# A software pipeline re-timed: convolution normalised three steps ahead of the output projection, rank products later in a step, late weight chunks split ahead of the scaling

### Which function is being tuned?

```python
conv = conv_group(u, dw_w, dw_b, ln_g, ln_b)     # GLU, depthwise conv, LayerNorm, swish
h = h + concat([attn, conv]) @ w_out             # 2048 tokens x 1024, w_out 1024 x 1024
hn = rms_norm(h, norm2_g)
logits = hn @ router_w + router_b                # 32 experts
top_val, top_idx = lax.top_k(logits, 4)
gates = softmax(top_val)
h = h + moe(hn, top_idx, gates)                  # its down bias is added while routing

def layer_norm(x, g, b):
    mu = mean(x); var = mean(square(x - mu))
    return (x - mu) * rsqrt(var + LN_EPS) * g + b
```

### What was edited?

Lags are counted anew: the output projection moves from lag 6 to lag 3 behind the mean, so the convolution is centred at lag 1, scaled at 2 and multiplied by its sigmoid at 3 (before: 1, 3 and 5), with everything behind the projection keeping its distance from it. On TensorE the rank products come behind the transposes and the variance instead of ahead of them. VectorE's order in a step becomes swish, split, early weight chunks, ranks, centring, bias sum, scaling, residual, picks, row norm, gate weights, late weight chunks; ScalarE's becomes split, turned copy, gate copy, convolution root, convolution square, sigmoid, weight chunks, row square and root, exponentials. The chunks of w_out are split in steps 1 to 3 instead of 1 to 5. The convolution root waits for the centring of the next tile instead of the mean two tiles on, and the variance no longer waits for a centring.

```diff
--- before.py
+++ after.py
@@ -1054,7 +1054,11 @@
         x = a["x"][0]
         w_attn = a["w_out"][0, 0:ATTN].rearrange("(g i d) n -> g i d n", g=N_KV, d=HEAD)
         w_conv = a["w_out"][0, ATTN:].rearrange("(c p) n -> c p n", p=P)
-        W_STEPS = [[], [0], [1, 2], [3, 4], [5, 6], [7]]
+        LATE = {1: [0], 2: [1, 2, 3]}
+        EARLY = {3: [4, 5, 6, 7]}
+        POOLED = {2: [1], 3: [3, 5, 7]}
+        COPIED = {1: [0], 2: [2, 4, 6]}
+        SPLIT_END = 3
 
         b_low = slice(2 * EXPERTS, 3 * EXPERTS)
         b_raw = x_t[0]
@@ -1068,9 +1072,9 @@
 
             return tile.unsqueeze(1).to_broadcast([P, CC, P])
 
-        def weights_at(t):
-
-            return W_STEPS[t] if isinstance(t, int) and t < len(W_STEPS) else []
+        def weights_at(t, steps):
+
+            return steps.get(t, []) if isinstance(t, int) else []
 
         sources = (((k.qT, 0), slice(0, GROUP)), ((k.conv, META), slice(GROUP, KD)))
         with nc.Block() as block:
@@ -1101,7 +1105,7 @@
                     sp.wait_ge(h2b_ready, t + 1)
                     sp.dma_start(k.out[0, ds(t * P, P), :], h2b[par][:, :]).then_inc(h2b_stored[par], 16)
 
-                pipeline(sp, TILES, [(9, store_h2), (7, store_hn), (5, load)])
+                pipeline(sp, TILES, [(6, store_h2), (4, store_hn), (2, load)])
                 for s in range(2):
                     sp.wait_ge(hn_stored[s], 16 * (TILES // 2))
                     sp.wait_ge(h2b_stored[s], 16 * (TILES // 2))
@@ -1124,11 +1128,10 @@
                             tile_entry[par][:, j, :], None).then_inc(scattered[par], 16)
 
                 def weight_low(t, par, m):
-                    for kk in weights_at(t):
-                        if kk % 2 == 1:
-                            pool.wait_ge(w_high_odd, kk // 2 + 1)
-                            pool.tensor_tensor(w_low[:, kk, :], w_raw[kk][:, :],
-                                               w_high[:, kk, :].bitcast(F32), ALU.subtract).then_inc(w_low_odd, 1)
+                    for kk in weights_at(t, POOLED):
+                        pool.wait_ge(w_high_odd, kk // 2 + 1)
+                        pool.tensor_tensor(w_low[:, kk, :], w_raw[kk][:, :],
+                                           w_high[:, kk, :].bitcast(F32), ALU.subtract).then_inc(w_low_odd, 1)
 
                 def shift_rows(t, par, m):
                     pool.wait_ge(sigmoid_ready, t + 1)
@@ -1138,7 +1141,7 @@
                     ins.then_inc(shifted, 1)
 
                 pool.wait_ge(ln_loaded, 32)
-                unrolled(pool, TILES, [(4, shift_rows), (9, scatter), (0, weight_low)])
+                unrolled(pool, TILES, [(0, weight_low), (2, shift_rows), (6, scatter)])
                 for s in range(2):
                     pool.wait_ge(scattered[s], 16 * TOP * (TILES // 2))
 
@@ -1194,9 +1197,9 @@
                     act.wait_ge(var_ready, t + 1)
 
                     if isinstance(t, int):
-                        act.wait_ge(mean_ready, min(t + 3, TILES))
+                        act.wait_ge(centred, min(t + 2, TILES))
                     else:
-                        act.wait_ge(mean_ready, t + 3)
+                        act.wait_ge(centred, t + 2)
                     wait(act, scaled, t - 1)
                     nc.scalar.activation(deviation[par][:, :], mv_ps[:, P:2 * P], ACT.Sqrt, scale=1.0 / CONV,
                                          bias=k.eps[:, 1:2]).then_inc(deviation_ready, 1)
@@ -1206,19 +1209,19 @@
                     wait(act, swished, t - 1)
                     if isinstance(t, int) and t == 0:
                         act.wait_ge(ln_loaded, 32)
-                    for c in range(CC):
+                    for c in reversed(range(CC)):
                         ins = nc.scalar.activation(sig[par][:, c, :], z(t, c), ACT.Sigmoid, scale=gain[:, c:c + 1],
                                                    bias=shift[:, c:c + 1])
                     ins.then_inc(sigmoid_ready, 1)
 
                 def weight_high(t, par, m):
-                    for kk in weights_at(t):
-                        if kk % 2 == 0:
-                            act.wait_ge(w_loaded[kk], 32 if kk < GROUP else 16)
-                            nc.scalar.activation(w_high[:, kk, :], w_raw[kk][:, :], ACT.Copy).then_inc(w_high_ready, 1)
-
-                pipeline(act, TILES, [(9, copy_gates), (3, root_conv), (8, copy_turned), (6, split_high), (7, square),
-                                      (8, exponentials), (1, square_conv), (4, sigmoid_conv), (0, weight_high)])
+                    for kk in weights_at(t, COPIED):
+                        act.wait_ge(w_loaded[kk], 32 if kk < GROUP else 16)
+                        nc.scalar.activation(w_high[:, kk, :], w_raw[kk][:, :], ACT.Copy).then_inc(w_high_ready, 1)
+
+                pipeline(act, TILES, [(3, split_high), (5, copy_turned), (6, copy_gates), (2, root_conv),
+                                      (1, square_conv), (2, sigmoid_conv), (0, weight_high), (4, square),
+                                      (5, exponentials)])
 
             @block.tensor
             def _(pe):
@@ -1297,16 +1300,14 @@
 
                 def variance(t, par, m):
                     pe.wait_ge(squared, t + 1)
-
-                    pe.wait_ge(centred, min(t + 2, TILES))
                     wait(pe, deviation_ready, t)
                     for c in range(CC):
                         mm = nc.tensor.matmul(mv_ps[:, P:2 * P], ones[:, :], side[par][:, c, :], start=c == 0,
                                               stop=c == CC - 1)
                     mm.then_inc(var_ready, 1)
 
-                unrolled(pe, TILES, [(6, project_left), (8, ranks), (7, turn), (8, biases), (2, variance), (0, mean),
-                                     (6, project_right), (7, router)])
+                unrolled(pe, TILES, [(3, project_left), (4, turn), (1, variance), (5, ranks), (0, mean), (5, biases),
+                                     (3, project_right), (4, router)])
 
             @block.vector
             def _(dve):
@@ -1428,8 +1429,14 @@
                     dve.wait_ge(shifted, t + 1)
                     nc.vector.tensor_tensor(z(t), z(t), sig[par][:, :, :], ALU.mult).then_inc(swished, 1)
 
-                def weight_parts(t, par, m):
-                    for kk in weights_at(t):
+                def weight_late(t, par, m):
+                    weight_parts(t, LATE)
+
+                def weight_early(t, par, m):
+                    weight_parts(t, EARLY)
+
+                def weight_parts(t, steps):
+                    for kk in weights_at(t, steps):
                         if kk % 2 == 1:
                             dve.wait_ge(w_loaded[kk], 32 if kk < GROUP else 16)
                             nc.vector.tensor_copy(w_high[:, kk, :], w_raw[kk][:, :]).then_inc(w_high_odd, 1)
@@ -1437,16 +1444,16 @@
                             dve.wait_ge(w_high_ready, kk // 2 + 1)
                             nc.vector.tensor_tensor(w_low[:, kk, :], w_raw[kk][:, :],
                                                     w_high[:, kk, :].bitcast(F32), ALU.subtract).then_inc(w_low_even, 1)
-                    if isinstance(t, int) and t == len(W_STEPS) - 1:
+                    if isinstance(t, int) and t == SPLIT_END and steps is EARLY:
                         dve.wait_ge(b_loaded, 48)
                         nc.vector.tensor_copy(b_parts[:, :], b_raw[0:3 * EXPERTS, :]).then_inc(w_high_odd, 1)
                         dve.wait_ge(w_high_odd, KD // 2 + 1)
                         nc.vector.tensor_tensor(b_parts[b_low, :], b_raw[b_low, :], b_parts[b_low, :].bitcast(F32),
                                                 ALU.subtract).then_inc(bias_split, 1)
 
-                pipeline(dve, TILES, [(9, put_rows), (9, add_biases), (6, split_low), (7, residual), (1, centre),
-                                      (8, pick_top), (7, norm_rows), (8, weigh_top), (3, scale_conv), (5, swish),
-                                      (0, weight_parts)])
+                pipeline(dve, TILES, [(3, swish), (3, split_low), (0, weight_early), (6, put_rows), (1, centre),
+                                      (6, add_biases), (2, scale_conv), (4, residual), (5, pick_top),
+                                      (4, norm_rows), (5, weigh_top), (0, weight_late)])
 
 
 def plan(k):
```

### What does the profiler show before the change?

The page is one execution under the profiler, slowest core; times in us unless marked ns, Lnnn a source line. Parts: engine busy times, 40 slices in busy tenths (PEclk is TensorE's granted clock), DMA queues, the critical chain, the costliest instruction groups (busy, mean ns, idle before and its releaser), DMA issues.

```text
span 3572.2 us, 61467 instructions
## 1 busy us (share of the span) xinstructions
PE 3444.2 (96%) x22018; PEld 3063.9 (86%) x22018; DVE 2285.4 (64%) x3068; ACT 1628.6 (46%) x2336; POOL 859.0 (24%) x817
## 2 busy tenths in 40 slices
PE   8999989979949999999999999999999999999998
PEld 6777766668838999999999999899999999999997
DVE  2389988657755555555556666566666676676775
ACT  2222269856623333343444444444444454454454
POOL 0000034324422222222222232212222322322222
PEclk9999989989969999999999999999999999999999
DMA  3000000032224555555556666566667667667666
GB/s 114 24 18 24 1 25 0 1 101 101 96 87 152 165 165 160 166 169 170 172 180 184 187 192 194 176 212 211 212 199 236 215 214 237 215 214 233 216 217 192
DMA packets 385384, 539.82 MB, mean 151 GB/s; under 512 B 22386, under 2 KB 288627, under 8 KB 385236
## 3 DMA queue, kind: packets, MB, share of 16 engines
q1 hardware_dynamic: 356516, 454.56, 38.6%
q0 software_dynamic: 25712, 82.50, 10.0%
q10 hardware_dynamic: 3040, 1.14, 0.2%
HBM read 478.74 MB, written 59.38 MB: 151 GB/s over the span
## 4 chain that ended last, share of the span: by engine, by line
PE 69%; DMA 0%; issue 0%; DVE 0%; ACT 0%; POOLq 0%; POOL 0%; ACTq 0%
PE experts_gu_ps L1887 15%; PE experts_gu_ps L1886 15%; PE experts_gu_ps L1888 15%; PE experts_dn_ps L1902 8%; PE experts_dn_ps L1900 8%; PE experts_dn_ps L1901 8%; PE experts_xt_ps L1865 2%; DMA experts_xs<-hn_rows,experts_index 0%; DMA experts_index<-slot_list 0%; DVE experts_wl L1934 0%; ACT experts_wh L1801 0%; POOL experts_xs L1738 0%; POOLq L1594 0%; POOLq L1602 0%; DVE experts_xl L1942 0%
## 5 line engine op out<-in xcount | busy, mean ns | idle before, releaser
L1886 PE MATMUL experts_gu_ps<-experts_xh,experts_wh 128*128 128x256 f32 (+12 forms) x4096 | 1185.7, 289 | 4.6 <-issue 3.0
L1887 PE MATMUL experts_gu_ps<-experts_xl,experts_wh 128*128 128x256 f32 (+12 forms) x4096 | 1186.3, 290 | 0.0
L1888 PE MATMUL experts_gu_ps<-experts_xh,experts_wl 128*128 128x256 f32 (+12 forms) x4096 | 1185.5, 289 | 0.0
L1934 DVE TENSOR_TENSOR experts_wl<-experts_raw,experts_wh 128x2048 fp32r<-128x2048 f32 x388 | 1012.1, 2616 | 193.4 <-ACT experts_wh L1801 193.4
L1886 PEld LDWEIGHTS experts_gu_ps<-experts_xh,experts_wh 128*128 128x128 f32 x4096 | 779.9, 190 | 6.6 <-issue 5.4
L1887 PEld LDWEIGHTS experts_gu_ps<-experts_xl,experts_wh 128*128 128x128 f32 x4096 | 780.2, 190 | 1.2
L1888 PEld LDWEIGHTS experts_gu_ps<-experts_xh,experts_wl 128*128 128x128 f32 x4096 | 779.8, 190 | 0.0
L1801 ACT ACTIVATE experts_wh<-experts_raw 128x2048 fp32r<-128x2048 f32 x388 | 740.3, 1908 | 9.7 <-DMA experts_raw<-in_w_gate_up 9.5
L1968 DVE TENSOR_SCALAR experts_g_act<-experts_gu_ps,bias_gu 128x256 f32<-128x256 f32 (+1 forms) x256 | 137.9, 539 | 633.0 <-PE experts_gu_ps L1888 633.0
L1830 ACT ACTIVATE experts_sg<-experts_g_act 128x256 f32<-128x256 f32 (+1 forms) x256 | 118.3, 462 | 860.0 <-DVE experts_g_act L1968 860.0
L1900 PE MATMUL experts_dn_ps<-experts_wh,experts_ah 128*128 128x512 f32 x1232 | 491.4, 399 | 0.0
(11 more groups left out here) (248 smaller groups left out, 3820.4 us busy)
## 6 DMA issues: line engine op xcount, KB each, us to landing
experts_raw<-in_w_gate_up SPq DMA_DIRECT2D x520, 512.0 KB, 4.4
experts_raw<-in_w_down SPq DMA_DIRECT2D x256, 512.0 KB, 4.7
project_x_rows<-in_x SPq DMA_DIRECT2D x16, 512.0 KB, 3.6
route_x_t<-in_x SPq DMA_DIRECT2D x16, 512.0 KB, 4.1
hn_rows<-route_hn SPq DMA_DIRECT2D x16, 512.0 KB, 2.9
out<-route_h2b SPq DMA_DIRECT2D x16, 512.0 KB, 2.6
project_w_in<-in_w_in SPq DMA_DIRECT2D x8, 896.0 KB, 8.8
hn_rows<-attend_zeros SPq DMA_DIRECT2D x3, 512.0 KB
```

Of the source, the lines that this page charges most:

```text
L1886: nc.tensor.matmul(o, h[:, kk, at], xh[:, kk, 0:width], start=kk == 0, stop=False)
L1887: nc.tensor.matmul(o, h[:, kk, at], xl[:, kk, 0:width], start=False, stop=False)
L1888: mm = nc.tensor.matmul(o, lo[:, kk, at], xh[:, kk, 0:width], start=False, stop=kk == KD - 1)
L1934: nc.vector.tensor_tensor(wl[c % 3][:, ks, :], raw[(2 * c + part) % 3][:, :, :], wh[c % 3][:, ks, :].bitcast(F32), ALU.subtract) \
```

### How fast was the old version?

| | |
|---|---|
| median of 3 runs | 3571.49 us (3569.51 to 3578.12) |
| profiled execution | 3573.76 us, span 3572.2 us |
| TensorE busy over the span | 3444.2 us (96%) |
| VectorE / ScalarE / GpSimd busy | 2285.4 us (64%) / 1628.6 us (46%) / 859.0 us (24%) |
| first and last start of an output projection matmul | 753.5 us, 1006.0 us |

### What was expected?

TensorE bound the routing steps before; a VectorE and ScalarE ring of 18.0 us against 16.56 was to bind them after. Sum: -8.5 + 5 - 1 + 19 = +14.5 us, or 3586 us, range 3565 to 3602.

### Faster or slower?

The kernel now needs 0.73% more time.

| | before | changed |
|---|---|---|
| median | 3570.89 us (4 runs) | 3598.56 us (4 runs, 3593.58 to 3601.94) |
| ratio, 95% interval | | 1.0073 [1.0057, 1.0089] |
| profiled execution / span | 3573.76 / 3572.2 us | 3601.94 / 3600.3 us |
| TensorE busy over the span | 3444.2 us | 3449.6 us |

The kernel became 27.7 us slower. The first fence has the lines of the kernel after that answer to the earlier trace rows: the last low chunk and the first projection, from the timeline. "..." marks lines left out.

What follows compares the result with a forecast made beforehand.

Steps and rivals of the forecast that it cites:

- the head: Before the first projection: two fewer normalised tiles in front put it near 745 instead of 753.48, a gain of 8.5 us.
- the tail: Later rank products were to return about 1 us of waits, entered as -1 in the sum.
- the ring: Routing stage's steady steps: one closed chain of VectorE and ScalarE tasks, 18.0 us against 16.56, losing 19 us.
- 8.4 on VectorE: VectorE's part of the ring: 7.5 us in the trace plus about 0.9 for the centring and a reciprocal.
- 9.4 on ScalarE: ScalarE's part of the ring: about 8.1 us plus a 1.28 us table load for the row root behind the sigmoid.
- handovers: Passing work between engines within the ring, put at 0.2 us a step.
- The 19 us: Loss in the routing stage over 13 full steps, from a ring of 18.0 us against 16.56.
- Moved products: Three means and two variances, about 1 us each, fall from idle time into busy steps and take back 5 us.

### Why was the prediction right, and where it was too small?

The prediction said: slower, 3586 us, in a range of 3565 to 3602; because a ring of VectorE and ScalarE tasks of about 18.0 us would take the place of TensorE's 16.56 us as the length of a step. Measured were 3598.56 us, 27.7 more than before, ratio 1.0073 [1.0057, 1.0089]. Direction and mechanism held; the forecast of +14.5 us was about half of the loss. In the two profiled executions the loss was 28.1 us, 13.6 more than forecast: 8.1 of them lie in the experts stage, for which the sum had no term, 3.2 between the first and the last residual of the stage `route` (24 forecast, 27.2 measured), and 2.7 in the head, which gained less; the tail gave back 0.4 more. This is where its terms stood.

- **The main cause: the ring.** In the changed kernel two steps take 36.99 us, 18.5 us each, against 16.4 before, with no engine full: of 220 us in the middle of the stage TensorE is busy 203, VectorE 156, ScalarE 139. TensorE's bias products wait 17.5 us for ScalarE's gate copy. Edits inside the ring showed it. ScalarE's copy of the turned rows made twice, 1.05 us more in the ring, made steps at full clock 1.05 to 1.08 us longer, though ScalarE is idle for a third of the time (the kernel took 3620.49 us, 22 more; by an estimate about 15 of them are the copies, the rest lies where TensorE's clock fell). One table load of 1.28 us less a step, with an identity in place of the row root, brought it to 3578.62. VectorE's swish moved ahead of the gate weights, so that the split no longer waits behind them, brought it to 3579.05, with nothing computed less. Each of the last two gives back 19 to 20 us, about 16 of them between the first and last residual. An attempt that failed belongs here too: with the row square put ahead of the convolution sigmoid the kernel was expected to come back to 3571 us and took 3616.2, as the sigmoid then stood between the row root and the exponentials, and VectorE waited 2.55 us for these before the gate weights.
- **Its size.** The forecast was 18.0 us for the ring, made of 8.4 on VectorE, 9.4 on ScalarE and 0.2 of handovers. In the changed kernel two kinds of step alternate, 17.64 and 19.35 us (from one row square to the next, 868.94, 886.58 and 905.93). VectorE has 8.36 and 9.38 us of them, ScalarE 8.18 and 9.47, handovers and waits between the two 1.10 and 0.50. So two terms were too small: the handovers (0.8 us on average), and VectorE in every second step, where it takes 4.24 us instead of 3.32 from the reciprocal behind the row root to the swish, 0.44 us of that idle for no reason that the profile shows. In the shorter step the square-root load of the convolution root runs ahead of VectorE's centring and costs the ring nothing, but VectorE's bias sum, which had no term, holds the scaling up by 0.64 us behind the root. In the longer step the load comes only after the centring, as the timelines below show. The forecast had this load in every step, so it is the hidden load that made the ring shorter than forecast on ScalarE, and the exposed one is not what made it longer.
- **Number of steps.** The 19 us were 13 steps of 1.44 us. Only nine of the 15 distances between residuals are over 18 us, and these grew by 1.7 to 3.4 us each; the first four grew by 0 to 1.1 us. Too many steps and too small a loss in each partly cancel in the sum, which is luck.
- **The head.** The first projection was put at 745 us, 8.5 us earlier than before. It came at 746.79 us, 6.7 earlier, and the first residual 5.8 earlier. The wait is, as forecast, for the low part of the last w_out chunk on GpSimd. GpSimd took 3.25 us for the chunk ahead of it and 2.72 for the last, 2.35 and 2.34 before, and between them it waited 0.63 us for VectorE's conversion of that chunk, which took 2.83 us instead of the 0.68 of before. These three add up to 1.9 us, about the 1.8 by which the start was missed.
- **Moved products.** Three means and two variances of 1 us each, made in idle time before, were expected to fall into busy steps, 5 us. Between the first and last projection TensorE had 24 more mean and 16 more variance matmuls, 5.2 us. The amount held. That it adds to the ring's loss is not shown: the last six distances between residuals, which had no means any more before, grew from 15.2 to 17.7 us on average, 15.0 us in all, and the first nine by 12.2, but TensorE waits for the gate copy in these last steps too, so the ring and the moved products cannot be told apart there.
- **The tail.** 1 us was expected back from the later rank products; the stretch from the last residual to the first gate/up product became 1.4 us shorter (78.2 to 76.8). With the rank products put back ahead of the transposes it was 78.5 us again, but other variants with the later rank products had 76.1 to 78.8, so that the 1 us is not shown to be theirs. That kernel took 3599.0 us, no different from 3598: in the steps the place of the rank products is worth nothing, since TensorE then waits 14.9 us for the gate weights and 2.9 for the gate copy instead of 17.5 for the gate copy.
- **What had no term.** The experts stage, which the change does not touch, was 8.1 us longer in the trace after and 3.6 us longer in a second trace of the same kernel (2495.6 and 2491.2 us against 2487.6); in the five traces of its variants it was 1.0 to 7.5 us longer. At least 4.4 of the 8.1 is chance. Part may not be: all seven traces of kernels with the new pipeline have a wait of 4.1 to 5.1 us of VectorE in one place of that stage that the profile lays to nothing it shows, and TensorE waits 0.8 to 1.6 us in all behind VectorE near it, and the one trace of before has neither. Why is open, and no run here tells it.

The timelines, all of the changed kernel; ScalarE first in a step where the load hides, then in the next:

```profile
878.13 1.28 ACT L1204 ACT_TABLE_LOAD   x1
880.94 0.37 ACT L1204 ACTIVATE route_deviation<-route_mv_ps,eps 128x128 f32<-128x128 f32 x1 [1.52 <-DVE conv L1419]
```

```profile
899.45 1.28 ACT L1204 ACT_TABLE_LOAD   x1 [2.80 <-issue]
900.74 0.37 ACT L1204 ACTIVATE route_deviation<-route_mv_ps,eps 128x128 f32<-128x128 f32 x1
```

And VectorE in the same two places (centring, bias sum, and the reciprocal that begins the scaling):

```profile
880.21 0.69 DVE L1419 SCALAR_TENSOR_TENSOR conv<-route_mv_ps,conv 128x512 f32 x1 [0.33 <-DVE route_token L1406]
880.82 1.22 DVE L1412 TENSOR_TENSOR route_h2b<-route_gb_ps,route_h 128x1024 f32<-128x1024 f32 x1
881.95 0.94 DVE L1424 RECIPROCAL route_deviation<-route_deviation 128x128 f32<-128x128 f32 x1
...
898.69 0.69 DVE L1419 SCALAR_TENSOR_TENSOR conv<-route_mv_ps,conv 128x512 f32 x1 [0.18 <-DVE route_token L1406]
...
901.14 0.95 DVE L1424 RECIPROCAL route_deviation<-route_deviation 128x128 f32<-128x128 f32 x1 [0.63 <-ACT route_deviation L1204]
```

The root follows the start of the centring by 0.7 us in the first step and by 2.05 us in the second, and the scaling begins 1.74 and 2.45 us after it: the bias sum takes back half of what the hidden load saves.

The Trainium skill, page "ScalarE: Activation LUTs", section "Table sets: the hidden batching unit", advises to batch activations by table set. The trace agrees on what it is worth here: in the kernel before, the row root found the table of the convolution root in place; in the changed order the sigmoid stands between them and a load of 1.28 us is made. The same page of the Trainium skill, section "What ACT_TABLE_LOAD costs", puts a switch at about 2.66 us, 1.28 of load and 1.38 of a drain. Here the measurement decides: from the end of the read of ScalarE's accumulator behind the row square to the start of the root it is 1.31 us with the load (870.08 to 871.39, changed kernel) and 0.04 us without it (882.37 to 882.41, identity in place of the row root), so a switch cost 1.27 us in this ring.

### What carries over to other kernels?

When several in-order engines hand tiles to each other, the length of a step can be set by the longest ring through their task lists and not by the busiest engine, as it was here; add up each ring, in the order of the lists, before lags are shortened, because lag is what keeps a task of one tile out of the ring of another. When such a ring binds, the wait that the profile prints on the costliest engine names the last link only: moving the waiting work moves the wait (with the rank products put back in front, 17.5 us became 14.9 + 2.9), and here only edits inside the ring shortened it. And a reordering takes a link out only if nothing that the ring needs is pushed behind it: the row square ahead of the sigmoid gained nothing and cost 18 us, some 13 of them where TensorE's clock fell; the swish ahead of the gate weights gave back 19.

### What did the runs show of the hardware?

- An automatic table load ran ahead of a wait in one place and after it in another: in the same loop the convolution root's load started 2.1 us before VectorE's centring in one half and after it in the other, although both halves have the same source line. The root came 1.3 us later after the centring for it, the scaling behind it 0.7 us.
- VectorE's conversion of a w_out chunk (128x1024) took 0.68 us alone and 2.83 us while GpSimd subtracted another chunk (740.05 to 743.30); the swish in the head took 2.82 us beside such a subtraction, and 0.69 us in the steps. Beside GpSimd's scaling of convolution rows (730.15 to 733.38) a conversion of the same size took 0.68 us, so not every instruction of GpSimd slowed it. The Trainium skill, page "GPSIMD Engine Reference", section "8. Key points", says that GpSimd shares its SBUF interfaces with VectorE and contends with some of its instructions; these rows agree with that.
- In the changed kernel TensorE waited 1.3 to 1.9 us for the gate copy in step after step from 860 to 990 us and kept its full clock, 2.4 GHz (granted clock 1.00); after a wait of 2.15 us that ended at 1004.3 us the granted clock fell to 0.50, which is 1.2 GHz, for about 3 us. A second trace of the same kernel has the same fall also at 860 us, after a wait of 1.85 us. With the turned copy made twice, between 795 and 960 us, the clock fell within 1 us of the end of waits of 1.74, 2.92 and 2.89 us, and did not fall after one of 2.87 us. So the length of the wait alone does not tell whether the clock falls. In that kernel TensorE was busy 258.6 us between the first and last residual instead of 246.2 for the same products.
